# w_up: odd chunks multiply the low weights before the high ones

### What is the reference?

```python
# x: (1, 256, 2048) float32, w_up: (2048, 2 * 5632) float32
x = x + merged @ w_out[i]
h = rms_norm(x, norm_ffn_g[i])
u = causal_dwconv(h @ w_up[i], ffn_conv_w[i])
u_g, u_v = jnp.split(u, 2, axis=-1)
x = x + (jax.nn.silu(u_g) * u_v) @ w_down[i]
```

### What does the change do?

In chunks 1, 3, 5 and 7 of each group the loop over the low weights comes ahead of the loop over the high ones. The `stop` flag goes with the loop that is last.

```diff
-        def wide_chunk(c, part, kt, first, last, i, step):
+        def wide_chunk(c, part, kt, first, last, low_first, i, step):
...
-            for k, j, w in tiles:
-                nc.tensor.matmul(wide[part][:, j, :], w_hi[:, c % RING, w], h_both[:, kt + k, :, :].rearrange("p h s -> p (h s)"),
-                                 start=first and k == 0, stop=False, skip_group_check=True)
-            for k, j, w in tiles:
-                mm = nc.tensor.matmul(wide[part][:, j, S:2 * S], w_lo[:, c % RING, w], h_hi[:, kt + k, :],
-                                      start=False, stop=last and k == 1, skip_group_check=True)
+
+            def joined():
+                for k, j, w in tiles:
+                    mm = nc.tensor.matmul(wide[part][:, j, :], w_hi[:, c % RING, w], h_both[:, kt + k, :, :].rearrange("p h s -> p (h s)"),
+                                          start=first and k == 0, stop=last and low_first and k == 1, skip_group_check=True)
+                return mm
+
+            def low():
+                for k, j, w in tiles:
+                    mm = nc.tensor.matmul(wide[part][:, j, S:2 * S], w_lo[:, c % RING, w], h_hi[:, kt + k, :],
+                                          start=False, stop=last and not low_first and k == 1, skip_group_check=True)
+                return mm
+
+            if low_first:
+                low()
+                mm = joined()
+            else:
+                joined()
+                mm = low()
             mm.then_inc(chunk_used, 1)
...
-                    wide_chunk(c0 + 8 * part + j, part, 2 * j, j == 0, j == 7, i, 16)
+                    wide_chunk(c0 + 8 * part + j, part, 2 * j, j == 0, j == 7, j % 2 == 1, i, 16)
```

### Where does the old version spend its time?

The page is one execution under the profiler, slowest core; times in us unless marked ns, Lnnn a source line. Parts: engine busy times, 40 slices in busy tenths (PEclk is TensorE's granted clock), DMA queues, the critical chain, the costliest instruction groups (busy, mean ns, idle before and its releaser), DMA issues.

```text
span 1590.8 us, 21516 instructions
## 1 busy us (share of the span) xinstructions
PE 1577.1 (99%) x7834; PEld 1333.2 (84%) x7834; DVE 1043.8 (66%) x1224; ACT 783.2 (49%) x927; POOL 33.3 (2%) x52
## 2 busy tenths in 40 slices
PE   8999999999999999999999999999999999999998
PEld 6888888888888888888888888888888888888887
DVE  5699866666677556655577777764457777765554
ACT  6454554544555444454555555543345555554543
POOL 4000100000000000000000000000000000000000
PEclk9999999999999999999999999999999999999999
DMA  7666655665665666556666666666666666656564
GB/s 245 198 172 184 181 171 170 182 178 173 198 177 169 202 194 198 185 186 186 181 189 174 196 186 196 189 194 193 191 186 191 177 195 188 197 186 189 177 202 147
DMA packets 155955, 297.16 MB, mean 187 GB/s; under 512 B 9559, under 2 KB 11955, under 8 KB 155888
## 3 DMA queue, kind: packets, MB, share of 16 engines
q1 hardware_dynamic: 155376, 296.00, 61.8%
q0 software_dynamic: 480, 0.25, 0.1%
q10 hardware_dynamic: 32, 0.01, 0.0%
HBM read 294.12 MB, written 2.10 MB: 186 GB/s over the span
## 4 chain that ended last, share of the span: by engine, by line
PE 98%; DVE 1%; DMA 0%; ACT 0%; issue 0%; SPq 0%; ACTq 0%; DVEq 0%
PE psum L492 21%; PE psum L493 21%; PE psum L494 21%; PE psum L476 20%; PE psum L479 11%; PE psum L593 1%; PE psum L638 0%; DMA raw<-in_w_in 0%; PE psum L559 0%; DVE w_lo L1158 0%; PE psum L649 0%; PE psum L519 0%; PE psum L626 0%; PE psum L607 0%; ACT w_hi L848 0%; PE psum L543 0%
## 5 line engine op out<-in xcount | busy, mean ns | idle before, releaser
L1158 DVE TENSOR_TENSOR w_lo<-raw,w_hi 128x1024 fp32r<-128x1024 f32 x550 | 669.5, 1222 | 462.9 <-ACT w_hi L848 462.1
L848 ACT CAST w_hi<-raw 128x1024 fp32r<-128x1024 f32 x550 | 575.4, 1050 | 633.2 <-PE psum L494 480.0
L476 PE MATMUL psum<-h_both,w_hi 128*128 128x512 f32 x1408 | 352.6, 392 | 0.0
L492 PE MATMUL psum<-w_hi,h_both 128*128 128x512 f32 x864 | 342.4, 396 | 2.8 <-DVE h_both L1180 2.8
L493 PE MATMUL psum<-w_lo,h_both 128*128 128x512 f32 x864 | 337.1, 390 | 0.0
L494 PE MATMUL psum<-w_hi,h_both 128*128 128x512 f32 x864 | 337.1, 390 | 0.0
L476 PEld LDWEIGHTS psum<-h_both,w_hi 128*128 128x128 f32 x1408 | 253.4, 189 | 45.4
L479 PEld LDWEIGHTS psum<-h_both,w_lo 128*128 128x128 f32 x1408 | 192.1, 190 | 13.7
L479 PE MATMUL psum<-h_both,w_lo 128*128 128x256 f32 x1408 | 196.3, 282 | 0.0
L492 PEld LDWEIGHTS psum<-w_hi,h_both 128*128 128x128 f32 x864 | 162.7, 188 | 36.2 <-issue 3.5
L494 PEld LDWEIGHTS psum<-w_hi,h_both 128*128 128x128 f32 x864 | 162.6, 188 | 34.6
(11 more groups left out here) (261 smaller groups left out, 1087.8 us busy)
## 6 DMA issues: line engine op xcount, KB each, us to landing
raw<-in_w_up SPq DMA_DIRECT2D x176, 512.0 KB, 3.8
raw<-in_w_gate SPq DMA_DIRECT2D x96, 512.0 KB, 3.7
raw<-in_w_in SPq DMA_DIRECT2D x90, 512.0 KB, 3.6
raw<-in_w_down SPq DMA_DIRECT2D x88, 512.0 KB, 4.5
raw<-in_w_out SPq DMA_DIRECT2D x32, 512.0 KB, 4.5
raw<-in_w_ple_gate SPq DMA_DIRECT2D x32, 512.0 KB, 4.6
raw<-in_w_moba_out SPq DMA_DIRECT2D x16, 512.0 KB, 4.6
raw<-in_w_conv_out SPq DMA_DIRECT2D x8, 512.0 KB, 4.2
```

Source lines behind the costliest of these rows:

```text
L476: nc.tensor.matmul(wide[part][:, j, :], w_hi[:, c % RING, w], h_both[:, kt + k, :, :].rearrange("p h s -> p (h s)"), start=first and k == ...
L492: nc.tensor.matmul(o, sh, w_hi[:, c % RING, w], start=first and k == 0, stop=False, skip_group_check=True)
L848: A.copy(w_hi[:, c % RING, :], raw[:, c % RING, :]).then_inc(chunk_high, 1)
L1158: V.tensor_tensor(w_lo[:, c % RING, :], raw[:, c % RING, :], w_hi[:, c % RING, :].bitcast(F32), ALU.subtract).then_inc(chunk_split, 1)
```

### How fast was the old version?

| | before |
|---|---|
| median of 3 runs | 1593.89 us (1593.53 to 1594.17) |
| profiled execution | 1592.96 us, its span 1590.8 us |
| TensorE busy | 1577.1 us, 99% |
| joined matmuls, L476 | 1408, mean 392 ns |
| low matmuls, L479 | 1408, mean 282 ns |
| granted TensorE clock | full in all 40 slices |

### Did it help?

Change in run time: -0.12%.

| | before | after |
|---|---|---|
| median of 22 runs | 1593.69 us (1592.87 to 1594.43) | 1591.74 us (1590.59 to 1592.65) |
| ratio to before | | 0.9988, 95% interval 0.9982 to 0.9993 |
| span of the profiled execution | 1590.8 us | 1589.5 us |
| busy sum of the joined matmuls | 352.6 us | 336.2 us |
| busy sum of the low matmuls | 196.3 us | 182.9 us |

The kernel became faster by 1.95 us, 0.12%; the interval runs from 1.1 to 2.9 us. The forecast had been 1593.6 us with a lower end of 1591.8. The busy sums fall by far more than the time. A run of matmuls is counted up to the end of its last one, which reaches into the next run (a joined run of 16 is 3.82 us of busy time and 3.65 us from its start to the next run's), and after the change there are half as many runs. The busy sums are no measure of the gain, and what follows is read from starts.

A forecast was written before the change was run, and what follows sets the result against it. TensorE's matmuls were taken to bound the w_up stages. From 1593.89 us, 176 removed changes worth 0 to 1.8 us were counted as a few tenths, giving 1593.6 us, range 1591.8 to 1594.9.

The forecast's parts named there:

- TensorE alone sets the time in w_up: w_up stages: the chain of waits is only matmuls; a chunk takes 1.84 us joined plus 0.95 us low, 2.79 us.
- no wait, byte or instruction is added or taken away: w_up chunks: each is waited for before either loop and given back after the second, so other engines see the same moments.
- 176 of the 352 changes between joined and low go: w_up, 22 groups: 15 changes inside a group plus one to the next become 8, one inside each chunk.
- a change between the two kinds of matmul is free within the reading: w_up, between joined and low runs: a change costs nothing within 0.01 us; the sum is 1593.89 us minus a few tenths.
- the step across the seam: w_up: joined to low is as long as joined steps, 0.230 us; low to joined, 0.95 us are eight steps of 0.119.
- a change could be worth 0.01 us at most, 0 to 1.8 us for 176: w_up, the changes removed: with a reading of 0.01 us, 176 of them are worth 0 to 1.8 us.
- sixteen low matmuls in a row might outrun their weight loads: w_up, 88 seams: loads 0.134 us apart cost eight matmuls 0.015 us each, 10.6 us, giving 1604.5 us; chance of slower 0.05.

### Why was the prediction wrong, and what it had right?

The main cause: a run of 512-column matmuls (the joined ones, with `w_hi`) that follows a run of 256-column ones (the low ones, with `w_lo`) loses about 0.028 us over its first five steps, the low run gets back about 0.008 at its own start, and 0.020 us are lost for each such pair of changes. The change halves the pairs, from 176 to 88, and saves 88 x 0.020 = 1.8 us; 1.95 us was measured (1593.69 to 1591.74 us, interval 1.1 to 2.9). It shows in the chain of waits: 16 joined matmuls in a row take 3.65 us where two runs of eight took 3.68, and a pair of chunks takes 5.567 us in place of 5.587.

- That TensorE alone sets the time in w_up, and that no wait, byte or instruction is added or taken away: right. The chain of waits stays pure matmul, and the w_down stage between the two w_up stages took 130.6 us in both profiles.
- That 176 of the 352 changes between joined and low go: right.
- That a change between the two kinds of matmul is free within the reading, so that the whole change is worth a few tenths of a microsecond: this is the step that failed. Each pair of changes costs 0.020 us. The forecast compared the step across the seam with the mean step inside the run, found 0.230 us in both, and concluded that nothing is lost. But the seam's cost does not lie in the seam's own step. It is spread over the five steps behind it, and so it was inside the mean it was compared with. In the kernel after, a run of 16 shows it apart: five steps of 0.232 us on average, then steps of 0.227. Eight in a row average 0.230, and this run average was taken for the pace.
- The profile before held the right comparison. The first joined run of a w_up stage follows 512-column matmuls of the stage before, and it took 1.81 us (at 1162.85); those behind a low run took 1.84. The 0.03 us lay open between two lines of the same list. Over 88 runs that is 2.4 us with the unrounded 0.028, less the 0.7 us that the low runs get back.
- That a change could be worth 0.01 us at most, 0 to 1.8 us for 176: the upper end, given as an error of reading, was the size. The forecast then took a few tenths as likeliest, and its range ended at 1591.8 us, just above the 1591.74 measured. That it named a slightly shorter time was an allowance for the error of reading and no cause that it had found.
- That sixteen low matmuls in a row might outrun their weight loads, 1604.5 us: did not happen. The timeline of the kernel after has a run of sixteen with no gap:

```profile
894.26 2.08 PE L484 MATMUL psum<-h_both,w_lo 128*128 128x256 f32 x16
896.18 3.82 PE L478 MATMUL psum<-h_both,w_hi 128*128 128x512 f32 x16
```

  With 0.28 us for the last, the low run's 15 steps average (2.08 - 0.28) / 15 = 0.120 us, no slower than in runs of eight. The mean distance between load starts of 0.134 us, on which that rival rested, was an artefact. It divided a stretch whose first load starts a long joined step, 0.22 us, ahead of the second (905.23 and 905.45); the other loads of the run start 0.12 us apart, like the matmuls.

What the runs exclude, and what they leave: with the low loop reading the same weights tensor as the joined one the kernel took 1593.92 us, ratio 1.0002 (0.9993 to 1.0011), and kept its 1.84 us runs, so it is not the switch of weights. With both loops 512 columns wide it took 1740.52 us, as expected without any loss (1740.4), and every joined run took 1.81 us, so it goes with the change of width. An earlier loop of the kernel before, with other operands and another place in PSUM, has the same late start where 256 columns change to 512 (five steps in 1.16 us, then 0.227 each), so it isn't the joined loop's own tensors or the half of the bank that the low matmuls write. With the low loop first in seven of eight chunks it took 1593.33 us and kept 1.84 us behind each low run, so it is not the place of the low loop. With the two forms alternating at every matmul it took 1599.77 us, 0.0067 us lost for each pair of changes: the loss is smaller for shorter runs. For low runs of eight and of sixteen it is the same, since a chunk before loses 2.793 - 1.813 - 0.960 = 0.020 us and a pair of chunks after loses 5.567 - 3.627 - 1.920 = 0.020. What in TensorE needs five long steps to settle was not found, and no run here looks inside it.

The Trainium skill bears on how this is read. "Perfetto Trace Analysis", section "Tensor Engine Instruction (MATMUL, LD_WEIGHTS)", says that the reported end of a matmul is an estimate from its size while the start is recorded. No run here shows how the ends are made; the trace does show that durations mislead: the busy sums fell by 16.4 and 13.4 us for a gain of 1.95 us.

"TensorE: Matmul & The Clock Gate", section "Back-to-back issue gap", gives an isolated gap of columns / 2.4 + 2.5 ns at full clock (an estimate from it: 109 ns for 256 columns, 216 for 512), and says that in a stream of weight loads and matmuls both operations set the spacing. The settled steps measured here are 120 and 227 ns at a full granted clock, longer than the isolated gap. Its sustained figure of about 131 ns at 512 columns isn't seen in this trace, and the measurement decides. No run here changes the weight loads alone, so what part they have in the spacing isn't shown.

### What carries over to other kernels?

To price a seam between two kinds of matmul, compare whole runs: one that follows its own kind and one that follows the other kind. A step at the seam against the mean of the run hides what the run itself contains. Where a stream of TensorE is already without waits, putting matmuls of one width together is worth about 0.02 us for each pair of changes removed at runs of eight, so it pays only where there are hundreds of such pairs; splitting the runs to single matmuls cost 6.3 us here. And a sum that says "zero, but up to 1.8 us by the reading" should be narrowed before a likeliest value is chosen, by averaging over many runs of either kind.

### What was not expected of the hardware?

- The delay after a change from 256 to 512 columns is not one gap. It is five uneven steps (0.233, 0.236, 0.228, 0.233, 0.231 us) that together are 0.028 us late, after which 512-column matmuls start every 0.227 us (eight in 1.813). The change from 512 to 256 goes the other way: two steps that together are 0.008 us early.
- 256-column matmuls settle at 0.120 us a step, and 512-column ones at 0.227: both 0.013 us above their columns at the granted 2.4 GHz (256 / 2.4 = 107 ns, 512 / 2.4 = 213 ns), whichever tensor the weights came from.
- Alternating widths at every matmul loses less per change (0.0067 us a pair) than runs of eight (0.020), though more per chunk (0.053 against 0.020).
